# Dealing the kept rows of each gathered tile to the partitions in turn

**Profile.** The page is one execution under the profiler, slowest core; times in us unless marked ns, Lnnn a source line. Parts: engine busy times, 40 slices in busy tenths (PEclk is TensorE's granted clock), DMA queues, the critical chain, the costliest instruction groups (busy, mean ns, idle before and its releaser), DMA issues.

```text
span 398.6 us, 5747 instructions; the slowest of 8 cores (395.2 to 398.6 us)
## 1 busy us (share of the span) xinstructions
PE 293.8 (74%) x1970; PEld 110.7 (28%) x1970; DVE 137.0 (34%) x223; ACT 118.9 (30%) x241; POOL 123.4 (31%) x141
## 2 busy tenths in 40 slices
PE   0399875779779567668525274988889999989865
PEld 0133322236223012024004131122222344345422
DVE  0500544600100012205222859999998110020001
ACT  0202201001500123010001026789988646520001
POOL 0000000024000000000584027889888764516400
PEclk9999998989755688556555655589999969999999
DMA  7999999999999999999999999999999999999991
GB/s 188 327 344 341 339 337 346 340 345 320 331 343 334 343 342 344 344 344 326 321 319 347 340 341 340 341 344 337 307 335 313 344 345 335 341 344 330 334 305 67
DMA packets 18927, 129.61 MB, mean 325 GB/s; under 512 B 2599, under 2 KB 2983, under 8 KB 3367
## 3 DMA queue, kind: packets, MB, share of 16 engines
q1 hardware_dynamic: 9074, 65.22, 48.8%
q0 software_dynamic: 9392, 63.26, 47.2%
q10 hardware_dynamic: 434, 0.76, 0.7%
HBM read 132.83 MB, written 0.26 MB: 334 GB/s over the span
## 4 chain that ended last, share of the span: by engine, by line
PE 28%; SPq 28%; DMA 24%; issue 7%; DVE 5%; ACT 5%; POOL 2%; another core or an unknown queue 1%; POOLq 0%; ACTq 0%; DVEq 0%
SPq L313 25%; DMA ring<-in_weights 19%; PE ps L809 10%; PE ps L791 6%; DMA ring<-in_up,index 5%; ACT same L545 4%; PE ps L586 3%; PE ps L835 2%; SPq L317 2%; DVE ring L1068 2%; PE ps L820 1%; POOL ring L409 1%; PE ps L794 1%; PE ps L838 1%; PE ps L610 1%
## 5 line engine op out<-in xcount | busy, mean ns | idle before, releaser
L413 POOL DMA_INDIRECT ring<-in_down,index x32 | 48.2, 1507 | 125.4 <-PE ps L586 93.1
L545 ACT ACTIVATE same<-ps,small 128x1024 f32<-128x1024 f32 (+7 forms) x80 | 76.5, 962 | 30.5 <-PE ps L791 24.3
L1068 DVE SCALAR_TENSOR_TENSOR ring<-ring,xrep 128x2048 f32<-128x2048 f32 x32 | 71.4, 2287 | 15.5 <-DMA ring<-in_down,index 12.9
L586 PE MATMUL ps<-ring,hg 128*64 128x512 f32 x192 | 51.3, 669 | 29.4 <-DVE fold_rep L890 16.7
L809 PE MATMUL ps<-same,spread 128*32 128x512 f32 (+3 forms) x288 | 56.5, 641 | 3.4 <-DVE spread L1077 3.3
L409 POOL DMA_INDIRECT ring<-in_up,index_up x31 | 38.4, 1240 | 22.2 <-PE ps L838 11.5
L586 PE MATMUL ps<-ring,xg 128*32 128x512 f32 x128 | 28.8, 971 | 22.2 <-DMA ring<-in_weights 22.2
L791 PE MATMUL ps<-code 32*128 32x512 bf16 (+3 forms) x144 | 35.0, 414 | 9.4 <-ACT same L545 7.6
L835 PE MATMUL ps<-ring,spread 128*32 128x384 f32 x248 | 34.5, 529 | 5.2 <-DMA ring<-in_up,index_up 5.2
L586 PEld LDWEIGHTS ps<-ring,hg 128*64 128x64 f32 x192 | 14.5, 149 | 58.3 <-issue 58.0
L586 PE MATMUL ps<-ring,mix 128*32 128x512 f32 x128 | 23.6, 831 | 9.4 <-DMA ring<-in_weights 9.3
(11 more groups left out here) (173 smaller groups left out, 273.7 us busy)
## 6 DMA issues: line engine op xcount, KB each, us to landing
ring<-in_weights SPq DMA_DIRECT2D x60, 1024.0 KB, 33.6
pool_w<-in_pool_w SPq DMA_DIRECT2D x1, 1024.0 KB, 36.6
keys<-in_keys SPq DMA_DIRECT2D x1, 1024.0 KB, 33.9
hT<-in_hT ACTq DMA_DIRECT2D x1, 512.0 KB, 9.2
ring<-in_down,index POOLq DMA_INDIRECT x32, 35.0
ring<-in_up,index_up POOLq DMA_INDIRECT x31, 21.4
out<-out_sb SPq DMA_DIRECT2D x1, 192.0 KB, 2.1
vec<-in_vec ACTq DMA_DIRECT2D x1, 160.0 KB, 12.7
```

Of the source, the lines that this page charges most:

```text
L413: nc.gpsimd.indirect_dma_start(rows[:, :], None, down_d, bass.IndirectOffsetOnAxis(ap=index[:, i:i + 1], axis=0)).then_inc(s_rows[load % R ...
L545: nc.scalar.activation(same[n % len(same)][:, lo - h * SPLIT:hi - h * SPLIT], seen.rearrange("p a c -> p (a c)")[:, lo - h * SPLIT:hi - h ...
L586: m = matmul(ps[part:part + width, bank, :], stationary[:, k0 + k, :], ring[c % RING][:, k * COLS:(k + 1) * COLS], start=(r == 0 and k * w ...
L1068: v_.scalar_tensor_tensor(out=rows, in0=rows, scalar=1.0, in1=xrep[:], op0=ALU.mult, op1=ALU.mult, accum_out=hidden[:, i:i + 1]).then_inc( ...
```

**Timings so far.**

| what | value |
| --- | --- |
| median of 3 runs | 399.14 us |
| span of the profiled execution, slowest of 8 cores | 398.6 us |
| spans of the 8 cores | 395.2 to 398.6 us |
| TensorE matmul busy in the whole span | 293.8 us (74%) |
| TensorE busy in 280:300, 300:310, 310:320, 320:330 | 17.92, 9.68, 9.21, 9.56 us |
| TensorE busy in 330:340, 340:350, 350:360, 360:370 | 9.72, 9.68, 8.95, 9.99 us |
| VectorE busy in 260:280, 280:300, 300:310, 310:320 | 19.62, 19.79, 7.64, 2.25 us |
| share of the 16 DMA engines in 360:370, 370:380, 380:390, 390:398 | 0.99, 1.00, 0.84, 0.16 |
| DMA traffic of the span | 129.61 MB, mean 325 GB/s |
| gathers of `down` and `up` together | 9392 packets, 63.26 MB |
| longest wait of GpSimd for TensorE to free a ring buffer, from 270 on | 7.1 us |

**Reference program.**

```python
expert_idx = jnp.take_along_axis(cand_idx, pos, axis=-1)
gate = jax.nn.softmax(top_score, axis=-1).astype(xn.dtype)
...
    u = jnp.take(down, ib, axis=0)
    hidden = jnp.einsum("rd,rhkd->rhk", xb, u)
    act = gb * jax.nn.gelu(hidden, approximate=False)
    v = jnp.take(up, ib, axis=0)
    return jnp.einsum("rhk,rhkd->rd", act, v)
...
h = h + peer_ffn(rms_norm(h, ffn_norm_g[l]), peer_wq[l], peer_keys[l], peer_down[l], peer_up[l])
h = rms_norm(h, final_norm_g)
```

**Patch.** The slots of a tile whose rows are kept no longer stay on their partitions. TensorE ranks them (`rank_batch`), counting on from tile to tile; VectorE makes of the ranks, modulo 128, a matrix of zeros and ones (`put`, buffers `dealt`), in which consecutive ranks go to partitions in the order of `seat_of`, a step of 16 ranks passing over 16 groups of partitions. TensorE multiplies this matrix by the indices (`seat_batch`) and by the merged weights (`deal_weights`), and VectorE writes them back (`aim`, `keep_dealt`). The work of `aim` moves from GpSimd to VectorE. Up tiles 0 to 26 are added into one bank with 512 columns, where it was 384 and 128 in two banks; ahead of tile 27 ScalarE copies the sum out and TensorE puts it back into the two banks. The nine early `apply` calls come one row of comparisons later.

```diff
@@ -81,7 +81,15 @@
 MERGE_ROW = 17
 USES = ([("same", n) for n in range(ROW_END[MERGE_ROW])] + [("merge", 0)]
         + [("same", n) for n in range(ROW_END[MERGE_ROW], len(SAME))] + [("merge", 1)])
-UP_AFTER_ROW = {18 + i: i for i in range(9)}
+UP_AFTER_ROW = {19 + i: i for i in range(9)}
+
+
+AWAY = 1000.0
+MARK_AFTER_DOT, PUT_AFTER_DOT, AIM_AFTER_DOT = {17: 0, 22: 1, 27: 2}, {18: 0, 23: 1, 28: 2}, {19: 0, 24: 1, 29: 2}
+RANK_AFTER = {18: 0, 34: 1, 46: 2, 59: 3, 66: 4, 73: 5, 77: 6, 79: 7}
+PLACE_AFTER = {22: 0, 38: 1, 49: 2, 63: 3, 68: 4, 75: 5, 78: 6}
+TURN_AFTER = 61
+WHOLE = 27
 QUARTERED = 1
...
@@ -109,6 +117,8 @@
 B_SAME = (0, 2)
 B_EXTRA = (5, 7)
 B_SUM = 5
+B_RANK = 6
+B_DEALT = 5
 GATHERS = [(0, i) for i in range(TILES)] + [(1, i) for i in range(TILES)]
...
@@ -207,10 +218,18 @@
     not_after, _ = place("not_after", [P, P], BF16)
     weight, _ = place("weight", [P, TILES])
     later, _ = place("later", [P, TILES, SLOTS // SPLIT])
-    later_2, _ = place("later_2", [P, TILES, 2])
-    skip, _ = place("skip", [P, TILES])
+    keep, _ = place("keep", [P, TILES], BF16)
+    seat_of, _ = place("seat_of", [P, P])
+    before, _ = place("before", [P, P], BF16)
+    ones_bf, _ = place("ones_bf", [P, P], BF16)
+    kept_before, _ = place("kept_before", [P, TILES // BATCH], BF16)
+    top[0] = o_pool
+    dealt = [place("dealt0", [P, HALF, P])[0], at("dealt1", [P, HALF, P], F32, o_grep)]
     total, _ = place("total", [P, TILES])
-    keep, _ = place("keep", [P, TILES])
+    away, _ = place("away", [P, TILES])
+    seat_u, _ = place("seat_u", [P, TILES], U32)
+    seat, _ = place("seat", [P, TILES])
+    assert top[0] <= o_vec
     code = at("code", [P, SLOTS], BF16, o_hg)
     bits = at("bits", [P, TILES, 2, BITS], BF16, o_mid + 4 * SPLIT)
     bits_u = at("bits_u", [P, 2, TILES, BITS], U32, o_mid)
...
@@ -336,6 +359,9 @@
         nc.gpsimd.iota(part_id, [[0, 1]], base=0, channel_multiplier=1,
                        allow_small_or_imprecise_dtypes=True).then_inc(iota_ready, 1)
         nc.gpsimd.iota(shifts[:], [[1, BITS]], base=0, channel_multiplier=0).then_inc(shifts_ready, 1)
+
+        nc.gpsimd.iota(seat_of[:], [[8, 2], [64, 2], [1, 8], [16, 4]], base=0, channel_multiplier=0,
+                       allow_small_or_imprecise_dtypes=True).then_inc(seat_of_ready, 1)
         step = 0
...
@@ -362,35 +388,12 @@
         bound = nc.gpsimd.to_reg(EXPERTS - 1)
         bound_4 = nc.gpsimd.to_reg(4 * EXPERTS - 1)
-        def aim(b):
-
-            tiles = slice(BATCH * b, BATCH * (b + 1))
-            pool.wait_ge(same_kept, ROW_END[BATCH * (b + 1) - 1])
-            nc.gpsimd.tensor_tensor(later_2[:, tiles, :], later[:, tiles, 0:2], later[:, tiles, 2:4],
-                                    ALU.add).then_inc(index_up_step, 1)
-            pool.wait_ge(index_up_step, 5 * b + 1)
-            nc.gpsimd.tensor_tensor(skip[:, tiles], later_2[:, tiles, 0], later_2[:, tiles, 1],
-                                    ALU.add).then_inc(index_up_step, 1)
-            pool.wait_ge(index_up_step, 5 * b + 2)
-            nc.gpsimd.tensor_scalar(skip[:, tiles], skip[:, tiles], 1.0, float(EXPERTS), ALU.min,
-                                    ALU.mult).then_inc(index_up_step, 1)
-            pool.wait_ge(index_up_step, 5 * b + 3)
-            if b == 0:
-                pool.wait_ge(index_f_ready, 1)
-            nc.gpsimd.tensor_tensor(skip[:, tiles], skip[:, tiles], index_f[:, tiles],
-                                    ALU.add).then_inc(index_up_step, 1)
-            pool.wait_ge(index_up_step, 5 * b + 4)
-            nc.gpsimd.tensor_copy(index_up[:, tiles], skip[:, tiles]).then_inc(index_up_step, 1)
-            pool.wait_ge(index_up_step, 5 * b + 5)
-
         for n, (is_up, i) in enumerate(GATHERS):
             load, quartered = CHUNKS + n, i - (TILES - QUARTERED)
             if not is_up and i % TOPK == 0:
                 pool.wait_ge(index_ready, i // TOPK + 1)
-            if is_up and i == 0:
-                nc.gpsimd.tensor_copy(index_f[:], index[:]).then_inc(index_f_ready, 1)
             if is_up and i % BATCH == 0:
-                aim(i // BATCH)
+                pool.wait_ge(index_up_ready, i // BATCH + 1)
             if is_up and quartered >= 0:
                 for b in range(4):
...
@@ -547,6 +550,8 @@
                                  bias=not_all, accum_out=later[:, i, h:h + 1]).then_inc(same_kept, 1)
         nc.scalar.activation(small[:, 17:18], ones[:, 0:1], ACT.Sqrt)
+        act.wait_ge(up_used, WHOLE)
+        nc.scalar.activation(sum_sb[:], ps[:, B_UP[0], :], ACT.Copy).then_inc(sum_kept, 1)
         act.wait_ge(piece_done, PIECES - 1)
         nc.scalar.activation(junk2[:, 0:HEAD], ps[:, B_UP[0], 0:HEAD], ACT.Square,
                              accum_out=ssq4[:, 0:1]).then_inc(sq4, 1)
...
@@ -750,9 +755,7 @@
         pe.wait_ge(h1_sq, 4)
         for b in range(4):
             quarter = slice(b * OWN, (b + 1) * OWN)
-            matmul(ps[quarter, B_UP[0], 0:HEAD], ident[:, 0:OWN], h1[:, b * COLS:b * COLS + HEAD], start=True, stop=False)
-            m = matmul(ps[quarter, B_UP[1], 0:PIECE], ident[:, 0:OWN], h1[:, b * COLS + HEAD:(b + 1) * COLS],
-                       start=True, stop=False)
+            m = matmul(ps[quarter, B_UP[0], :], ident[:, 0:OWN], h1[:, b * COLS:(b + 1) * COLS], start=True, stop=False)
         m.then_inc(h1_added, 1)
         pe.wait_ge(index_ready, BLOCKS)
         pe.wait_ge(s_fg, 16)
...
@@ -821,6 +824,44 @@
                            ident[rows, rows], start=True, stop=True)
             m.then_inc(extra_merged, 1)
+        def rank_batch(b):
+
+            pe.wait_ge(keep_ready, b + 1)
+            if b:
+                pe.wait_ge(counted, b)
+                pe.wait_ge(index_up_ready, b)
+            first, after = BATCH * b, BATCH * (b + 1)
+            matmul(ps[:, B_RANK, first:after], before[:], keep[:, first:after], start=True, stop=False)
+            for i in range(first, after - 1):
+                matmul(ps[:, B_RANK, i + 1:after], ones_bf[:], keep[:, i:i + 1].broadcast_to((P, after - 1 - i)),
+                       start=False, stop=False)
+            matmul(ps[:, B_RANK, first:after], ones_bf[:], kept_before[:, b:b + 1].broadcast_to((P, BATCH)),
+                   start=False, stop=True).then_inc(ranked_slots, 1)
+
+        def seat_batch(b):
+
+            pe.wait_ge(dealt_ready, b + 1)
+            if b == 0:
+                pe.wait_ge(index_f_ready, 1)
+            for i in range(BATCH * b, BATCH * (b + 1)):
+                m = matmul(ps[:, B_RANK, TILES + i:TILES + i + 1], dealt[i // HALF][:, i % HALF, :], index_f[:, i:i + 1], start=True,
+                           stop=True)
+            m.then_inc(seated, 1)
+
+        def deal_weights(half):
+
+            pe.wait_ge(extra_added, half + 1)
+            for j in range(HALF):
+                i = HALF * half + j
+                m = matmul(ps[:, B_DEALT, j * OWN:(j + 1) * OWN], dealt[half][:, j, :], spread[:, i, :], start=True, stop=True)
+            m.then_inc(weights_dealt, 1)
+
+        def put_back():
+
+            pe.wait_ge(sum_kept, 1)
+            matmul(ps[:, B_UP[0], 0:HEAD], ident[:], sum_sb[:, 0:HEAD], start=True, stop=False)
+            matmul(ps[:, B_UP[1], 0:PIECE], ident[:], sum_sb[:, HEAD:COLS], start=True, stop=False)
+
         def stay_busy():
             for _ in range(BUSY):
...
@@ -831,6 +872,12 @@
             pe.wait_ge(merged, i // HALF + 1)
             wait_loaded(pe, up_load(i))
             rows = ring[up_load(i) % RING][:, :].rearrange("p (j b c) -> p b j c", j=PIECES, b=4)
+            if i < WHOLE:
+                for b in range(4):
+                    m = matmul(ps[b * OWN:(b + 1) * OWN, B_UP[0], :], spread[:, i, :], rows[:, b, :, :],
+                               start=False, stop=(i == WHOLE - 1))
+                m.then_inc(up_used, 1)
+                return
             for b in range(4):
                 matmul(ps[b * OWN:(b + 1) * OWN, B_UP[0], 0:HEAD], spread[:, i, :], rows[:, b, 0:PIECES - 1, :],
                        start=False, stop=False)
...
@@ -842,6 +889,8 @@
         collected = 0
         for u, (kind, n) in enumerate(USES):
             if kind == "merge":
+                if n:
+                    seat_batch(TILES // BATCH - 1)
                 while collected < (len(SAME) if n else ROW_END[MERGE_ROW]):
                     collect(collected)
                     collected += 1
...
@@ -853,9 +902,18 @@
                 while collected < n - 1:
                     collect(collected)
                     collected += 1
+            if n in RANK_AFTER:
+                rank_batch(RANK_AFTER[n])
+            if n in PLACE_AFTER:
+                seat_batch(PLACE_AFTER[n])
+            if n == TURN_AFTER:
+                deal_weights(0)
             if ROW_END[i] == n + 1 and i in UP_AFTER_ROW:
                 apply(UP_AFTER_ROW[i])
+        deal_weights(1)
         for i in range(len(UP_AFTER_ROW), TILES - 1):
```

(92 more changed lines are left out.)

**Estimate beforehand.** The prediction took the kernel, where the change acts, to be bound by its DMA engines at about 340 GB/s. 399.1 less 2.5 for the even deal plus 0.5 for later issue gave 397.1 us, range 394.0 to 401.5.

**After the run.** Run time went up by 9.3%.

The changed kernel took 436.42 us (median of 4 runs, 435.2 to 439.95) against 399.83 us for the kernel before on the same chip. The ratio is 1.0935, 95% interval 1.0904 to 1.0965. All eight cores are slower: their spans are 425.7 to 433.6 us.

The account below looks back on a forecast made before the run.

Parts of the forecast that it names:

- How far TensorE's stream is delayed: TensorE's stream up to the tenth up tile: that tile comes some 10 to 15 us later than before, VectorE's waits included.
- The price of dealing the weights: On TensorE: two sets of 16 matmuls, about 5 us, from sixteen of a similar kind that took 2.46 us.
- The price of ranks and indices: On TensorE: 9 small matmuls a batch at 0.15 us each, some 1.3 us, over 8 batches 10 us.
- The waits: TensorE's waits for VectorE: counted within the tenth up tile's 10 to 15 us delay, with no size of their own.
- What the DMA queue hides: Late gathers: a queue of about 20 us mostly hides GpSimd's later issue, 0.5 us charged; slack put at 12 us.
- The other side: Last seven gathers: delay exceeds the queue, engines dry around 370 us; 17 us gives about 402 us; slower by over 0.5%: 0.25.
- The gain from an even deal: End of the DMA transfers: of a 3.9 us shortfall from unevenly loaded engines, an even deal gives back about 2.5 us.

**Why the prediction was wrong.**

The prediction was 397.1 us with a range of 394.0 to 401.5, and the kernel took 436.42 us. It went wrong in one step and its consequence.

- **How far TensorE's stream is delayed (the step that failed).** The prediction put the tenth up tile, the first one applied after the comparisons, "some 10 to 15 us later than before". Its effect is seen when its ring buffer is filled again: 352.3 us before and 399.2 us after, mean of 8 cores, so 47 us. TensorE's stretch from the first comparison up to that tile grew by 46.7 us: 25.5 us of added matmuls, 13.8 us more of idle time, and 7.4 us by which its other matmuls took longer at a lower granted clock (0.76 where it had been 0.88). The first was put at 15 us, the second left almost no room, and the third was not in the sum.
- **The price of dealing the weights.** It was set at about 5 us for 32 matmuls, from sixteen "of a similar kind" that took 2.46 us. Those have a stationary tile of 32 x 128 and ran at a granted clock of 1.00; the new ones have 128 x 128 float32 and ran at 0.50. They took 7.0 us for sixteen, 14.0 us in all. The trace of before has sixteen of their shape at either clock, 32 records each, as a float32 matmul leaves two: 3.9 us at 1.00 (87.6 to 100.9 us) and 7.6 us at 0.50 (around 177 to 218 us):

```profile
L660 PE MATMUL ps<-fold,y_q 128*128 128x32 f32 x32 | 7.6, 402 | 4.7 <-ACT qT L468 4.7
...
L610 PE MATMUL ps<-pooled,pool_w 128*128 128x32 f32 x32 | 3.9, 277 | 0.0
```

  So the shape raises 2.46 us to 3.9, and the lower clock raises that to 7.0 or more. With the dealing of weights left out, that stretch of TensorE was 13 to 14 us shorter and the kernel took 425.66 us, where before took 404.48 us beside it.
- **The price of ranks and indices.** 10 us was set for 72 matmuls at 0.15 us, which would be 10.8. As the mean of 8 cores they moved the stream on by 11.9 us, of which ranking is 1.7. So this term was 1 to 2 us too small, and with the dealing the added matmuls are 25.5 us where 15 us were summed up. On ready constants they alone delayed the tile by 24.2 us.
- **The waits.** The 10 to 15 us left no room for them beside 15 us of matmuls, less what the wide bank saves. TensorE's idle time grew by 13.8 us. The new waits for VectorE are 9.8 us ahead of the first ranking, 3.3 us ahead of two index batches and 2.1 us around the dealing of weights. The longest, 10.4 us on the slowest core, could be looked for in the trace of before: TensorE asks for the first batch after comparison 18, and VectorE, busy for 19.90 of the 20 us from 240 to 260 us with dot products of 2.29 us, delivers it after dot product 17. There ScalarE starts the mask of that comparison at 267.8 us, and the dot product ends at 274.6 us. The two programs had to be laid side by side in time. The wait isn't cured at one place either: with the first batch marked five dot products sooner, TensorE waited 6.7 us at the next ranking, and the kernel took 437.15 us where before took 404.26 us beside it.
- **What the DMA queue hides.** The prediction stated 12 us of slack between the issue of the late gathers and the point where the engines run dry. This was right: 13 us were measured, as from the gather of up tile 25 to the end it takes 44.6 us with a queue ahead and 31.2 us from a standstill.
- **The other side.** The route by which the kernel would lose was named, a delay greater than the queue, and given 17 us and 402 us. The mechanism is the one that happened, with its size off by a factor of nearly three: 47 us less 13 us of slack gives 34 us, and 36.6 us were lost.
- **The gain from an even deal.** 2.5 us were expected. It is not seen and not refuted. After a standstill, the last seven tiles took 31.2 to 32.1 us to the end with dealt indices and 31.4 to 32.3 us with undealt ones. Seven tiles are few, and whether the deal helps where the engines never run dry was not tried.

**The main cause of the measured outcome:** TensorE sets when ring buffers come free in this stage, and its in-order stream up to up tile 9 grew by 46.7 us: 25.5 us of added matmuls, 13.8 us more of idle time, of which 9.8 are one wait for VectorE, and 7.4 us by which its old matmuls took longer at the lower granted clock. The gathers of the last seven tiles start 47 us later, and the DMA engines stand still (0 and 2 GB/s in two of 40 slices of the span, 10.84 us each). With the added matmuls alone, on ready constants, the kernel took 420.91 us against 404.26 us of before; with the waits and 7.6 us of the matmuls 420.39 us against 404.48 us; with gathers that did not wait for the new indices, and everything else kept, still 438.68 us. The wide bank alone took 404.86 us, beside the same 404.26 us.

**What to carry to other kernels.**

When an in-order engine frees the buffers of a DMA ring, compute how much delay the queue hides: the time from that issue to the end, less the time that the rest would need from a standstill. Compare with it the full length of what is put into that engine's stream, waits included. Price a small matmul by a row with the same stationary tile and at the granted clock that it will meet: sixteen of one shape took 3.9 us at 1.00 and 7.6 us at 0.50 in one trace. Count as a wait of TensorE only idle time of its matmuls, and not that of its weight loads, which also idle while it multiplies: ahead of the rankings those idled 14.9 us and the matmuls 10.4. For each wait of one engine on another look up at what time the other one's program gets there. A long wait of the issuing engine for an operand names the last link only: giving it that operand by another way, with all else kept, shows in one run whether it was the cause.

**What the runs showed of the hardware.**

The granted clock was at its lower level while TensorE was busy all the time. The table of stretches, TensorE alone, for the kernel after and for the kernel with the added matmuls alone (busy us and count, granted clock, DMA share, GB/s):

```profile
332.00:340.00 8.00, 8.00 (x40) 0.50 0.01 2
```

```profile
330.00:340.00 10.00, 10.00 (x48) 0.50 0.99 325
```

The first stretch is the dealing of weights (332.29 to 339.33 us) but for its last part, a stationary tile of 128 x 128 float32 for 32 columns each. The second takes in the end of the same work (324.22 to 331.26 us) and comparisons, adding up and an application behind it. So a row of full busy time is no sign of the upper clock. Other matmuls follow it as well: those of the second merge took 4.53 us at 0.50 where they had taken 2.46 us at 1.00.

That the dealing holds the clock down is not shown. In the kernel after, the clock had fallen before the dealing began: it was 1.00 from 325 to 328.9 us, with TensorE busy for 3.23 of 3.90 us, and 0.50 from 329 to 332 us.
